# Layer norm, second pointwise product and router tile by tile, in one program with the convolution

### Which function is being tuned?

```python
u = a * jax.nn.sigmoid(g)                      # a, g: halves of h @ w_pw1 + b_pw1
u = conv_general_dilated(pad(u, 30 left), w_dw[:, None, :], feature_group_count=D_MODEL) + b_dw   # 31 taps, causal
u = layer_norm(u, ln_g, ln_b)                  # (u - mean) * rsqrt(var + EPS) * g + b, over the 1024 channels
y = jax.nn.silu(u) @ w_pw2 + b_pw2
x = x + g1 * y
h = modulate(rms_norm(x, norm_ffn_g), sh2, sc2)
scores = jax.nn.sigmoid(h @ router_w)          # then two of 16 experts per token
x = x + g2 * grouped_moe(h, ...)
```

### Which lines change?

The programs `front` and `back` become one. Buffers of the later part lie over those of the earlier one that are no longer used (w2 over hT, the second half of v and s_h over the w1 buffers, the first half of v over x, ybuf over uv), with waits for their last readers. SyncE stores the last piece of v and loads v and w2 while the convolution still runs. The layer norm goes by tiles of 128 tokens and not by blocks of 512: VectorE adds each evicted piece to a running sum, from which one small matmul with a selecting matrix gives a tile's mean; ScalarE squares a tile in one instruction, and VectorE, no longer GpSimd, sums the squares over the eight channel groups in one reduce. In `moe`, VectorE splits four of the first expert's eight weight pieces before its first rows and four behind them.

```diff
+w2_h, w2_l = over("w2_h", [P, KD, D], F32R, at_h), over("w2_l", [P, KD, D], F32R, at_h + 4 * KD * D)
+vt1, s_h = over("vt1", [P, KD, TB], F32, at_w), over("s_h", [P, TT, KD, P], F32R, at_w + 4 * KD * TB)
+ybuf = uv_flat[:, 0:TT * D].rearrange("p (i n) -> p i n", i=TT)
+vt = [xt[:].rearrange("p i (b n) -> p (i b) n", b=2), vt1[:]]
+def vtile(n):
+    i = n % TT
+    return vt[n // TT % 2][:, :, i * P:(i + 1) * P]
+def tiles(n, *parts):
+    for f, shift in parts:
+        if 0 <= n + shift < NT:
+            f(n + shift)
...
 # SyncE, behind the loads of the convolution
+for k in range(1, 4):
+    load_w2(sp, k)
+load_v(sp, 0, KD - 2)
+load_w2(sp, 4)
+load_w2(sp, 5)
+for k in range(KD - 1):
+    load_v(sp, 1, k)
+load_w2(sp, 6)
+store_last_v(sp, 0)
+load_v(sp, 0, KD - 1)
+store_last_v(sp, 1)
+load_w2(sp, 7)
+load_v(sp, 1, KD - 1)
...
 # TensorE
+def mean(pe, n):
+    pe.matmul(ps_m[n % 2][:, 0:P], sel_p[:, n % FP, :], vacc[:, n // FP * P:(n // FP + 1) * P],
+              start=True, stop=True).then_inc(mean_full, 1)
+for n in range(-3, NT + 2):
+    tiles(n, (lambda t: pointwise2(pe, t, 0), 0), (lambda t: mean(pe, t), 3), (lambda t: variance(pe, t), 2),
+          (lambda t: turn_h2(pe, t), -2), (lambda t: pointwise2(pe, t, 1), 0), (lambda t: route_h2(pe, t), -2))
...
 # ScalarE
+def square_v(act, n):
+    act.wait_ge(center_done, n + 1)
+    if n:
+        act.wait_ge(qs_done, n)
+    act.activation(sq, vtile(n), ACT.Square).then_inc(sq_done, 1)
+def silu(act, n):
+    act.wait_ge(scale_done, n + 1)
+    for k in range(KD):
+        act.activation(vtile(n)[:, k, :], vtile(n)[:, k, :], ACT.Silu, bias=..., scale=...).then_inc(silu_done, 1)
+for n in range(-2, NT + 3):
+    tiles(n, (lambda t: square_x1(act, t), -1), (lambda t: copy_logits(act, t), -3),
+          (lambda t: deviation(act, t), 2), (lambda t: square_v(act, t), 3), (lambda t: copy_h2T(act, t), -2),
+          (lambda t: silu(act, t), 2), (lambda t: s_hi(act, t), 2))
...
 # VectorE
+def sum_v(dve, cz):
+    dve.wait_ge(z_ev, FP * (cz + 1))
+    if cz:
+        dve.wait_ge(vacc_done, cz)
+    dve.tensor_reduce(vred[:] if cz else vacc[:], uv[:, cz % 2, :, HC:].rearrange("p g n -> p n g"), AX_X,
+                      ALU.add).then_inc(vred_done if cz else vacc_done, 1)
+    if cz:
+        dve.wait_ge(vred_done, cz)
+        dve.tensor_tensor(vacc[:], vacc[:], vred[:], ALU.add).then_inc(vacc_done, 1)
+def sum_squares(dve, n):
+    dve.wait_ge(sq_done, n + 1)
+    if n >= 2:
+        dve.wait_ge(var_full, n - 1)
+    dve.tensor_reduce(qs[:, n % 2, :], sq.rearrange("p k n -> p n k"), AX_X, ALU.add).then_inc(qs_done, 1)
...
     split_taps(dve, cz)
+    w2_lo(dve, 0)
     for g in range(3):
         band(dve, FP * cz + g)
     u_lo(dve, 4 * cz)
     u_lo(dve, 4 * cz + 1)
+    w2_lo(dve, 1)
     band(dve, FP * cz + 3)
+    sum_v(dve, cz - 1)
...
+for n in range(-2, NT + 1):
+    tiles(n, (lambda t: second_norm(dve, t), -1), (lambda t: residual(dve, t, 0), 0), (lambda t: center(dve, t), 3),
+          (lambda t: scale_v(dve, t), 2), (lambda t: s_lo(dve, t), 1), (lambda t: sum_squares(dve, t), 3),
+          (lambda t: residual(dve, t, 1), 0))
...
 # moe, VectorE
-make_lo(dve, "in", 0)
+make_lo(dve, "in", 0, range(0, 4))
 dve_rows(dve, 0)
+make_lo(dve, "in", 0, range(4, KD))
```

More of the change, by code:

```diff
@@ L127, in kernel_program @@
                 csil_bc = inside("csil_bc", [P, KD, P], F32, 16384)
[L128 to L133, removed]
+                s_l = inside("s_l", [P, TT, KD, P], F32R, 0)
+                h2T = inside("h2T", [P, KD, P], F32, 16384)
+                rstd, qs = inside("rstd", [P, 2, P], F32, 20480), inside("qs", [P, 2, P], F32, 21504)
+                misc = fb("misc", [P, 3, D])
+                side = fb("side", [P, 2496])
+                hf, sig, u_st = (misc[:, i, :].rearrange("p (r n) -> p r n", r=2) for i in range(3))
+                wg = side[:, 0:640].rearrange("p (r g n) -> p r g n", r=2, g=FP)
+                wc_h, wc_l = fb("wc_h", [P, FP, NQ * FP], F32R), side[:, 640:960].rearrange("p (g n) -> p g n", g=FP)
+                bada = [side[:, 960 + i * H:960 + (i + 1) * H] for i in range(2)]
+                xr = [misc[:, 2, :], side[:, 0:D]]
+                sq = side[:, D:2 * D].rearrange("p (k n) -> p k n", k=KD)
+                h2, w2r = misc, misc
+                vacc, vred = fb("vacc", [P, NW]), fb("vred", [P, NW])
+                phase, sel_p = fb("phase", [P, FP]), fb("sel_p", [P, FP, P])
                 junk = fb("junk", [P, D], BF16)
@@ L140, in kernel_program @@
                 csil_d = fb("csil_d", [P, KD])
-                part = fb("part", [P, H])
-                small = fb("small", [P, 3, TT])
+                part = side[:, 1984:2496]
+                small = fb("small", [P, 6, TT])
+                ss2, r2, m2 = (small[:, i, :] for i in range(3, 6))
+                ybuf = uv_flat[:, 0:TT * D].rearrange("p (i n) -> p i n", i=TT)
+                vt = [xt[:].rearrange("p i (b n) -> p (i b) n", b=2), vt1[:]]
                 uv = uv_flat[:].rearrange("p (r g n) -> p r g n", r=2, g=FP)
@@ L217, in load_u, with load_v, store_last_v, load_w2 @@
                             "(g c) n -> c g n", c=GC)).then_inc(uv_in[cz % 2], 16)
+                def load_v(sp, q, k):
+                    if k < KD - 1:
+                        sp.wait_ge(v_out[k % 2], 16 * FP * (k // 2 + 1))
+                    else:
+                        sp.wait_ge(v_last[q % 2], 16 * TT)
+                    if q >= 2:
+                        sp.wait_ge(sl_done, TT * (q - 1))
+                    elif q == 1:
+                        sp.wait_ge(a_full, 2 * NC1)
+                    else:
+                        sp.wait_ge(t_full, 3 * KD)
+                    sp.dma_start(vt[q % 2][:, k, :].rearrange("p (i n) -> p i n", i=TT),
+                                 v_dram[k * P:(k + 1) * P, TT * (q % 2):TT * (q % 2 + 1), q // 2 * P:(q // 2 + 1) * P]).then_inc(v_in[q % 2], 16)
+                def store_last_v(sp, s_b):
+                    cz = KD - 1
+                    sp.wait_ge(z_ev, FP * KD)
+                    for p in range(TT * s_b, TT * (s_b + 1)):
+                        sp.dma_start(v_dram[cz * P:(cz + 1) * P, p, :].rearrange("(g c) n -> c g n", c=GC),
+                                     uv[GC * p:GC * (p + 1), cz % 2, :, HC:]).then_inc(v_last[s_b], 16)
+                def load_w2(sp, k):
+                    if k >= 3:
+                        sp.wait_ge(w2l_done, k - 2)
+                    elif k == 0:
+                        sp.wait_ge(hl_done, NB * KD)
+                    elif k == 1:
+                        sp.wait_ge(glu_done, 2 * NC1)
+                    else:
+                        sp.wait_ge(u_out[0], 16 * NC1)
+                        sp.wait_ge(u_out[1], 16 * NC1)
+                    sp.dma_start(w2r[:, k % 3, :], conv_w_pw2[0, k * P:(k + 1) * P, :]).then_inc(w2_in[k % 3], 16)
+                def load_xr(sp, n):
+                    if n >= 2:
+                        sp.wait_ge(x1_half, 2 * (n - 1))
+                    elif n == 0:
+                        sp.wait_ge(w2l_done, 6)
+                    else:
+                        sp.wait_ge(T_done, 2 * FP * KD)
+                    sp.dma_start(xr[n % 2], tile_rows(x_rows, n // TT, n % TT)).then_inc(xr_in[n % 2], 16)
                 @block.sync
@@ L267, in _ @@
                         load_w1(sp, 2 * C + 5)
-                    load_u(sp, KD - 1, 1)
+                        if cc == KD - 2:
+                            load_w2(sp, 0)
+                        if cc == KD - 1:
+                            for k in range(KD - 2):
+                                load_v(sp, 0, k)
+                    load_u(sp, KD - 1, 1)
+                    for k in range(1, 4):
[11 more added lines that the diff above has]
+                    load_v(sp, 1, KD - 1)
+                    load_xr(sp, 0)
+                    load_xr(sp, 1)
+                    for n in range(2, NT):
+                        if n % TT == 0 and n // TT + 1 < NB:
+                            for k in range(KD):
+                                load_v(sp, n // TT + 1, k)
+                        load_xr(sp, n)
+                    for i in range(TT):
+                        sp.wait_ge(x1_out[i], 16 * NB)
                     for i in range(2):
-                        sp.wait_ge(v_out[i], 16 * FP * KD // 2)
+                        sp.wait_ge(h2_out[i], 16 * NT // 2)
                 def rstd_of_x(pool, b):
@@ L323, in _ @@
                     store_v(pool, KD - 2)
-                    store_v(pool, KD - 1)
+                    for k in range(KD):
+                        pool.wait_ge(w2_in[k % 3], 16 * (k // 3 + 1))
+                        pool.tensor_tensor(w2r[:, k % 3, :], w2r[:, k % 3, :], g1_row[:], ALU.mult).then_inc(w2_scaled, 1)
+                    for n in range(NT):
+                        store_x1(pool, n)
+                        store_h2(pool, n)
                 def transpose_x(pe, b, k):
```

(124 more changed lines are left out.)

493 lines of the change are left out of this document (75 added, 418 removed).

### What does the profiler show before the change?

The page is one execution under the profiler, slowest core; times in us unless marked ns, Lnnn a source line. Parts: engine busy times, 40 slices in busy tenths (PEclk is TensorE's granted clock), DMA queues, the critical chain, the costliest instruction groups (busy, mean ns, idle before and its releaser), DMA issues. The chain is left out here.

```text
span 1828.3 us, 25529 instructions
## 1 busy us (share of the span) xinstructions
PE 1675.2 (92%) x7997; PEld 1367.8 (75%) x7998; DVE 928.3 (51%) x1228; ACT 580.7 (32%) x807; POOL 370.4 (20%) x507
## 2 busy tenths in 40 slices
PE   6899999999996398799757999999999999999997
PEld 2588888889884276577635887888888888888885
DVE  1445455555543853443295476465567664444222
ACT  2511172222222452333223253343445432231110
POOL 0000010211122425221101122222223232121221
PEclk9999999999998699999757999999999999999999
DMA  9555434454345124332227477475667773522110
GB/s 314 213 190 174 170 112 92 99 127 112 68 91 166 67 96 134 107 124 92 103 104 246 167 285 275 170 274 184 227 227 289 281 267 109 197 92 75 67 49 33
DMA packets 140470, 286.39 MB, mean 157 GB/s; under 512 B 13904, under 2 KB 72320, under 8 KB 140416
## 3 DMA queue, kind: packets, MB, share of 16 engines
q1 hardware_dynamic: 109872, 186.02, 30.8%
q0 software_dynamic: 30544, 99.64, 16.1%
HBM read 235.27 MB, written 58.20 MB: 161 GB/s over the span
## 5 line engine op out<-in xcount | busy, mean ns | idle before, releaser
L1448 PE MATMUL bank<-wi_h,xT_h 128*128 128x512 f32 x752 | 298.4, 397 | 6.5 <-issue 4.8
L1450 PE MATMUL bank<-wi_h,xT_l 128*128 128x512 f32 x752 | 294.6, 392 | 0.0
L1449 PE MATMUL bank<-wi_l,xT_h 128*128 128x512 f32 x752 | 294.4, 391 | 0.0
L354 PE MATMUL bank<-hT_h,w_h 128*128 128x512 f32 x512 | 203.8, 398 | 0.0
L356 PE MATMUL bank<-hT_h,w_l 128*128 128x512 f32 x512 | 199.6, 390 | 0.0
L355 PE MATMUL bank<-hT_l,w_h 128*128 128x512 f32 x512 | 199.5, 390 | 0.0
L1448 PEld LDWEIGHTS bank<-wi_h,xT_h 128*128 128x128 f32 x752 | 142.1, 189 | 36.2 <-issue 7.9
L1607 DVE SCALAR_TENSOR_TENSOR hid<-gate,w_slot,bank 128x512 f32<-128x512 f32 x47 | 35.0, 745 | 257.7 <-ACT gate L1536 257.7
L1450 PEld LDWEIGHTS bank<-wi_h,xT_l 128*128 128x128 f32 x752 | 142.0, 189 | 30.1
L1449 PEld LDWEIGHTS bank<-wi_l,xT_h 128*128 128x128 f32 x752 | 142.3, 189 | 28.4
L1308 DVE TENSOR_TENSOR wi_l<-wi,wi_h 128x1024 fp32r<-128x1024 f32 x128 | 150.6, 1221 | 15.9 <-ACT wi_h L1326 6.7
(11 more groups left out here) (232 smaller groups left out, 3012.7 us busy)
## 6 DMA issues: line engine op xcount, KB each, us to landing
wi<-in_moe_w_in_dram SPq DMA_DIRECT2D x128, 512.0 KB, 6.8
wo<-in_moe_w_out_dram SPq DMA_DIRECT2D x64, 512.0 KB, 5.1
w1r<-in_conv_w_pw_dram SPq DMA_DIRECT2D x32, 512.0 KB, 4.4
uv<-in_w_ada_dram SPq DMA_DIRECT2D x6, 2048.0 KB, 8.6
ada<-in_w_ada_dram SPq DMA_DIRECT2D x6, 2048.0 KB, 9.0
u_scratch<-u_st POOLq DMA_DIRECT2D x32, 256.0 KB, 2.6
uv<-u_scratch SPq DMA_DIRECT2D x64, 128.0 KB, 4.6
v_scratch<-uv POOLq DMA_DIRECT2D x64, 128.0 KB, 3.8
```

What stands on the lines that cost most here:

```text
L354: pe.matmul(ps, a_h, b_h, start=first, stop=False)
L1448: pe.matmul(ps, a_h, b_h, start=first, stop=False)
L1449: pe.matmul(ps, a_h, b_l, start=False, stop=False)
L1450: return pe.matmul(ps, a_l, b_h, start=False, stop=last)
```

### How fast was the old version?

| what | value |
|---|---|
| median of three runs | 1833.57 us |
| profiled execution | 1830.06 us, span 1828.3 us |
| TensorE busy, whole span | 1675.2 us (92%) |
| VectorE, ScalarE, GpSimd busy | 928.3, 580.7, 370.4 us |
| TensorE busy from 560 to 640 us | 6.14, 12.90, 0.00 and 16.96 us of each 20 |
| granted clock in the same four stretches | 0.67, 0.93, 0.50, 0.79 |
| last band of the convolution made by VectorE | at 558.48 us |
| mean product of TensorE (block 0) followed by VectorE's centring | from 585.23 us |

### What was expected?

TensorE was taken to set the time, by its matmuls and its waits between depthwise convolution and router. 1833.6 us less 28 (border) and 25 (waits and lost clock in the second product) gave about 1780 us, range 1764 to 1803.

### Did it help?

Faster: a run takes 2.2% less time than it did.

The kernel after takes 1793.72 us (median of four runs, 1791.2 to 1797.62) against 1834.65 us before: ratio 0.9783, 95% interval 0.9769 to 0.9797, so 40.9 us or 2.2% faster. The profiled execution has a span of 1789.4 us against 1828.3 us, 38.9 us less.

The account below looks back on a forecast made before the run.

Parts of the forecast that it names:

- The waits in the second product: Second pointwise product: most of the 23.8 us of TensorE waits and the clock lost with them go, saving 25 us.
- the length of a tile: Steady state of the second product: 68 matmuls and transposes on TensorE, 13.6 us a tile, 218 us for 16.
- the rotation by tiles: Steady state of the second product: no result is asked for in the same step it is begun.
- The border between convolution and second product: Between depthwise convolution and second pointwise product: the border costs about 39 us instead of 67, saving 28 us.
- the last convolution stage: End of the convolution: about 7 us longer, from VectorE's running sum and four w2 splits between its bands.
- the path from the last eviction to the second product: After the convolution: 9 us for v's last eighth, then a dozen passes, two table loads and hand-overs: 28 us.
- the 67 us for the border before: Kernel before: about 67 us pass in all between the last depthwise product and the second pointwise product.
- TensorE sets the pace of the steady state: Second product: TensorE sets the time at 13.6 us a tile; VectorE has about 10 us of work, ScalarE likewise.
- The first expert's split: Expert part: splitting the first expert's weights around its rows gives nothing, since its gather ends later.
- The strongest other way: Each tile step: VectorE and ScalarE chain runs in series with TensorE, 19 us a tile, 1845 us; slower given 0.03.

### Why the prediction came out as it did

The prediction was 1780 us with a range of 1764 to 1803; the measured 1793.72 us lie inside, 14 us above the 1780. The main cause of the gain is that the mean no longer needs GpSimd's sum of v behind a late load. With these sums alone left out of the kernel before (the mean then comes from one channel group of eight) and its order by blocks kept, it took 1804.59 us against 1834.82 us, 30.2 us less; the whole change brings 40.9 us. The converse, this sum put back on GpSimd in the changed kernel, was not tried. One term of the prediction came out at its size in part by luck, and the other was nearly three times too large.

**The waits in the second product (25 us predicted, 24.8 us measured from its first to its last matmul): the size is right, in part by luck.** The prediction saw TensorE wait 23.8 us for h2 and lose clock around it, and said that most of this would go. It went: 264.75 us became 239.91 us, and no wait for h2 is left. But two steps on the way were wrong.

The first is the length of a tile. It was put at 13.6 us, 218 us for 16 tiles, so that 24 us of a gap of 49 us were left for start-up and small waits. A tile takes 15.31 us, with TensorE busy throughout. The 68 matmuls and transposes were counted as the program writes them, and the 95 to 105 in 20 us are records of the trace; there each of the router's eight matmuls and those of the mean and the variance stand as two, so a tile has 78. The 24 us of small waits hardly existed: of the 239.91 us none is a wait, and the clock was below full only for the first ten long matmuls and once for 3.4 us. The short count and the allowance for waits cancelled.

The second is the reason. The prediction gave the rotation by tiles, and inside the product that did next to nothing. In the kernel before, GpSimd waited 26.08 us for v and summed it for about 9 us, with the root that h2 needs behind it in its queue. With that sum moved behind the root the wait for h2 fell from 23.8 to 5.0 us, but TensorE then waited 15.5 us for the sum, and the time was 1829.97 us, 0.2% less than before. With the sum left out and the order by blocks kept, the second product took 240.27 us from first to last matmul, 0.4 us more than in the changed kernel. What the changed kernel gains beyond that, 6.0 us, lies behind the last matmul of the product: with the blocks kept it is 19.71 us from there to the last logits, with a wait of 5.0 us for h2, since two tiles share a root, and in the changed kernel 13.73 us without this wait. With the squares back on GpSimd the changed kernel took 1807.3 us; there the product lost 11.8 us with a lower clock and not with a wait, so the loss can't be put down to a result that came late.

**The border between convolution and second product (28 us predicted, 10.2 us measured): the term was mis-sized.** It had three parts. First, the last convolution stage was to get 7 us longer, for VectorE's splits of w2 and its running sum; it got 20.4 us longer. The step that failed is that only VectorE's own work was counted. GpSimd now scales w2 there and right behind it, by eight multiplications of 2.3 to 2.4 us each (one of them took 4.83 us), and VectorE's instructions with two operands in SBUF stand still beside them: a band instruction of 0.82 us took 2.96 us, the first split 4.53 us. Ahead of that VectorE idled 11.38 us for that split's input, which GpSimd made only behind eight store issues, together 4.22 us, while the bands that TensorE needed stood behind the split. With the eight multiplications left out the last eviction came 13.0 us earlier, so that the stage was 7.4 us longer than before the change, close to the 7 us predicted for VectorE's own work. With the first piece only scaled ahead of the stores it came 3.4 us earlier, and one band instruction took 8.59 us instead. How the 13.0 us divide between the queue and the standing still is not shown further. Second, the path from the last eviction to the second product was put at 28 us and took 30.6 us: 9.4 us from the end of that eviction to tile 0's centring (9 predicted until v is back), then the passes as counted, and about 2.4 us in which VectorE waited for the last piece of w2. Third, the 67 us for the border before were 61.2 us, and the 39 us set against them were 4 us more than their own parts, 28 and 7.

**VectorE beside GpSimd.** The Trainium skill, page "SBUF — State Buffer", section "SBUF: two separate sides", says that VectorE, with two SBUF inputs against a GpSimd instruction that reads SBUF, shares one pair of ports with it as an exclusive lock, so that the loser blocks and isn't merely slowed. The trace agrees (0.82 us became 2.96 us beside one multiplication), and so does the reduce, which has one input: 3.94 us beside a multiplication, 3.89 us with none.

**TensorE sets the pace of the steady state: right, though not at 13.6 us a tile.** From 640 to 820 us TensorE was busy throughout at a clock of 1.00, with 99 to 107 records in 20 us, so 15.31 us for the 78 of a tile. No result was asked for too early: VectorE had 11.4 to 14.8 us of work in 20.

**The first expert's split (no gain predicted): in keeping with the trace.** The part behind the logits took 922.9 us instead of 920.8 us. It was not tried by itself.

**The strongest other way (1845 us, the chain in series at 19 us a tile)** did not come: a tile took 15.31 us, and the sums of squares were waited for only 13.8 us in all, for the first two tiles, ahead of the second product.

### What carries over to other kernels?

When an engine's wait is put down to a small instruction, look at what stands ahead of that instruction in its engine's queue, and then ask whether the big one there is itself needed by the same waiter a moment later: reordering took 18.8 us of wait off one name, put 15.5 us on another and gained 0.2%, while taking the sum away gained 1.6%. Before work is moved into a stage in which VectorE makes what TensorE waits for, count GpSimd's multiplications and additions there as VectorE's time too, a row of them as one piece. When a stage is put at so many instructions by so many in 20 us, take both numbers from the same list: here one came from the program and the other from the trace, and a tile was 1.7 us too short. And keep an operand that depends on a third engine's queue out of the middle of a critical in-order stream: the first split of 1.2 us held up bands that didn't need it, and with the splits moved behind the bands the stage ended 12.0 us earlier, far more than the splits' own 4.8 us.

### What did the runs show of the hardware?

- A VectorE instruction with two SBUF inputs did not get in between GpSimd's multiplications that follow one another directly. A band instruction of 0.82 us took 8.59 us beside three of them (6.93 us), and two splits of u, 1.30 us together, took 9.07 us beside three (7.02 us); each ended 0.6 to 0.7 us behind the third. By the records the band instruction began 0.96 us ahead of the first multiplication, so recorded starts don't tell which of the two is held. It goes the other way too: a multiplication recorded from 577.43 us took 4.83 us instead of 2.4, while VectorE had instructions with two SBUF inputs one behind the other until 580.02 us, and ended 2.2 us behind them.
- TensorE's clock can fall with no idle time recorded. In the kernel with w2's splits behind the bands, and in the one with the squares on GpSimd, it fell from full to half (2.4 to 1.2 GHz) in six and in eight of the 16 tiles, each time within 1.2 us behind the router's 16 matmuls of 128x16 in 1.96 us, and stayed there for seven or eight matmuls of 512 columns (0.63 us each in the records instead of 0.39), which makes the tile 1.6 us longer. In the profiled execution of the kernel after the same group came in every tile and was followed by such a fall once, at 839.35 us (at 655.51 us, for one, the next matmuls took 0.40 us). Why it spares most tiles of one kernel and fewer of the others was not found; in the kernel with the splits behind, the second product took 8.7 us longer, against 9.6 us gained ahead of it. The Trainium skill, page "TensorE: Matmul & The Clock Gate", section "What's actually happening", puts the lower clock down to idle time; here no idle time is recorded before these falls, and the measurement decides.
- A reduce over eight strided groups (128x2048 to 128x256) takes 3.7 to 3.9 us on VectorE, the one over 128x1024 1.9 to 2.0 us, about 1.9 ns for each element of a partition; the subtraction over as many elements, 128x1024, takes 1.22 us.
